# Hybrid decoder layer: the dilated key projection leaves the kernel, and queries meet the transposed key weights and then the raw tokens

## The chip, the cores and the metric

The kernel runs on the 8 cores of one Trainium2 chip. Each core works on its own: nothing is exchanged between cores, and each one returns 64 of the 512 output rows. The time is the device time of the slowest core, in microseconds. The trace used below is that of core 0, the slowest one of the profiled execution.

## The reference, cut to what matters

The layer takes x (512 tokens, 1024 channels). What the change touches is the attention branch: three groups of 8 heads of width 64, with dilations 1, 4 and 16, whose outputs are merged by their softmax denominators.

```
h = rms_norm(x, pre_mix_norm)                    # x * rstd(token) * pre(channel)
q, k, v = (h @ w_in)[... group g, head h ...]    # 64 columns each
s[q, t] = (q . k[t]) * 64**-0.5 + bias[g, h, distance]   # keys t of the same residue, in the window
p = exp(s - max); o = sum(p * v) / sum(p); merged over the groups by their log-sum-exp
```

Beside it stand a gated linear recurrence (HQ, F, I, OG below), sigmoid gates (G), the two branch projections (BH, BA), the output projection (WO), and a gated FFN with a short convolution (U up, D down). A score of groups 1 and 2 can be written in two orders, since k[t] = rstd[t] * sum_c pre[c] x[t, c] Wk[c]:

- first the keys, k = h Wk for all 512 tokens, then q . k
- first u[c] = pre[c] * (Wk[c] . q), a vector over the 1024 channels for each query and head, then sum_c u[c] x[t, c], times rstd[t]

## The kernel before, in words

Each core needs 66 query rows (its 64 tokens and a halo of 2), and keys and values of the tokens before them. The weights come in a stream of 75 units of 1 MB, in the order of `UNITS` (L62 to L71). A unit lands in one of the ring's slots `raw` (4 at first, 11 late in the kernel, when other tiles have died: `EXTRA_SLOTS`, L143), by a load that SyncE issues once the unit that was in the slot before has been used (L452 to L466). SyncE's queue is in order: a load that must wait holds all behind it.

TensorE multiplies in fp32r, and to keep float32's precision each product is made of three: ScalarE rounds a unit to its high part `w_hi` (L549), VectorE subtracts to get the low part `w_lo` (L712), and TensorE does high x high, high x low, low x high (L1016 to L1018). Some units are not split (`whole_weights`, L151): TensorE takes them as plain float32 at once, in two passes, which the trace shows as two MATMUL records for each. These are V1, V2 and half of the U units.

Units that need all past tokens (`PAST`: F, I, K1, K2, K0, V0) are the long ones: K1 and K2 each make 4 tiles of 128 channels x 512 tokens, 48 products for a 1 MB unit. Units that need the 66 query rows alone (HQ, Q0 to Q2, OG, G, WO, U) take 12 products each.

Each engine runs its own in-order list, written out by hand: for every n in `UNITS` it does the unit's own work and then whatever the tables say comes after unit n (`SCORES_AFTER`, `EXP_AFTER`, `TRANSPOSE_AFTER` and so on, L206 to L220). At the top of its step n, ScalarE and VectorE first split the units up to `split_ahead(n)` (L183, L595, L809), and only then read what TensorE has made. ScalarE's split waits for the landing of that unit (L542).

The scores before: VectorE copies the turned queries of a group into `qpad` (L859, L860), TensorE multiplies them with the keys (`scores`, L1260), VectorE adds the bias `table` (`read_scores`, L793). The table is written by 12 DMAs of GpSimd's queue from a scratch line in HBM (L524), issued after the recurrence is done (`o_done`, L518), for its home is shared with tiles of the recurrence. VectorE waits for it at L825 (step K0, half 0). The values of groups 1 and 2 already go the other way round (`values_unit`, L1098): probabilities meet raw tokens `x_tok` (4 matmuls, stationary 128x128, moving 136 columns, L1114), ScalarE and VectorE read half of the result each (`z`, L611 and L912), and 8 matmuls with the unsplit weights follow (stationary 128x64, moving 68 columns, L1123). There are 16 such steps.

Of the kernel before, what the change touches and what calls it, by code (L numbers as in the profile page):

```python
# [30 lines left out]
P = 128  # L31
# [17 lines left out]
QT0 = SEQ - RES * QJ  # L49
# [11 lines left out]
VALUES = ("V1", "V2")  # L61
UNITS = [(n, i) for n in ("F", "I", "HQ", "K1", "Q1", "K2", "Q2", "K0", "Q0", "V0", "OG") for i in range(2)]  # L62
# [11 lines left out]
PAST = ("F", "I", "K1", "K2", "K0", "V0")  # L74
# [16 lines left out]
FILLS = [(n, i) for n, (name, u) in enumerate(UNITS) if name != "D" and name not in VALUES and not (name in HALVES and u % 2 == 0)  # L91
# [34 lines left out]
TURN_BANK = {"HQ": 3, "Q1": 7, "Q2": 7, "Q0": 3, "OG": 3}  # L126
# [15 lines left out]
AFTER_OUT, AFTER_SCORES, AFTER_PAST, AFTER_PV, AFTER_GATES = 14, 22, 27, 42, 47  # L142
EXTRA_SLOTS = {AFTER_OUT: 4, AFTER_OUT + 1: 5, AFTER_PAST: 6, AFTER_SCORES: 7, AFTER_SCORES + 1: 8, AFTER_PV: 9, AFTER_GATES: 10}  # L143
# [3 lines left out]
HI_AFTER_PAST, HI_AFTER_PV = 22, 39  # L147
# [3 lines left out]
def whole_weights(n):  # L151

    return UNITS[n][0] in VALUES or UNITS[n][0] == "U" and UNITS[n][1] % 2 == 1

# [28 lines left out]
def split_ahead(n):  # L183
# [23 lines left out]
HQ_AFTER, STATE_AFTER, INTRA_AFTER, OUT_AFTER = AT["K1", 0], AT["K1", 1], AT["Q1", 0], AT["K2", 0]  # L207
ONORM_AFTER = AT["K2", 1]
# [28 lines left out]
def build(nc, A):  # L237
    ctx = ExitStack()
    with ctx:
# [23 lines left out]
        table_at, near_at = area(HEADS * KEYS * 4), area(HH * NEAR * 4 + 4 * KB + 6 * KB)  # L263
# [15 lines left out]
        K12 = [place(f"K{g}", [P, HH, RES, U], F32, kv_at + 8 * KB * (g - 1)) for g in (1, 2)]  # L279
        x_tok = place("x_tok", [P, RES, DM], F32, kv_at + 16 * KB)  # L280
# [29 lines left out]
        table = place("table", [P, HEADS, KEYS], F32, table_at)  # L310
        PT = place("PT", [P, 2, HEADS, RES, QJ], F32, table_at)
        PT12 = place("PT12", [P, 2, HEADS, RES, QJ], F32, table_at + 4352)
# [6 lines left out]
        qpad = [place(f"qpad{g}", [P, HH, RES, CH], F32, near_at + HH * NEAR * 4 + 4 * KB + 2 * KB * g) for g in range(3)]  # L319
# [55 lines left out]
        def turned_probs(pair, far, b):  # L375

            src = ps[:, LATE_BANKS[pair % 2][far], :].rearrange("p (h b r j) -> p h b r j", h=2, b=2, r=RES)
            return src[:, :, b, :, 0:QJ]
# [39 lines left out]
        tokens_landed, z_done, z_read = sem("tokens_landed"), sem("z_done"), [sem("z_read_act"), sem("z_read_dve")]  # L418
        merged_ready, mt_done, m_hi, m_split = sem("merged_ready"), sem("mt_done"), sem("m_hi"), sem("m_split")
# [24 lines left out]
        TURNED = ("HQ", "Q1", "Q2", "Q0", "OG")  # L444
# [6 lines left out]
        def _(sp):  # L451
            def load(n):  # L452
# [7 lines left out]
                if n == AFTER_SCORES:  # L460
                    sp.wait_ge(scores_done, 2)
# [31 lines left out]
        def _(pool):  # L493
# [24 lines left out]
            pool.wait_ge(o_done, 1)  # L518
            for g in range(3):
                step, width = (RES, NEAR) if g == 0 else (1, U)  # L520
                for r in range(RES):
                    first = LINE_AT[g] + (RES - 1 - r if g == 0 else 0)
                    src = bass.AP(A["lines"].tensor, A["lines"].offset + first, [[step, CH], [LINE, HEADS], [1, width]])
                    pool.dma_start(table[CH * r:CH * (r + 1), :, OFF[g]:OFF[g] + width], src).then_inc(table_landed, 16)  # L524
# [11 lines left out]
        def _(act):  # L536
# [55 lines left out]
            for n in range(N_UNITS):  # L592
# [9 lines left out]
                if n in EXP_AFTER:  # L602
                    act.wait_ge(low_ready, 1)
                    for h in EXP_AFTER[n]:
                        tell(act.activation(S[:, h, :], S[:, h, :], ACT.Exp, bias=low[:, h:h + 1], accum_out=L[:, h:h + 1]),
                             exp_done)
                if name in VALUES:
# [90 lines left out]
        def _(dve):  # L698
# [94 lines left out]
            def read_scores(g):  # L793
                dve.wait_ge(scores_done, {1: 1, 2: 2, 0: 3}[g])
# [3 lines left out]
                banks, each = ((4, 5, 6, 7), 2) if g == 0 else (((4, 5), 4) if g == 1 else ((6, 7), 4))  # L798
                for i, b in enumerate(banks):
                    first = (i // 2 + 4 * (i % 2)) if g == 0 else i  # L800
                    hs = slice(first, first + 2 * each - 1, 2)
                    tell(dve.scalar_tensor_tensor(S[:, hs, cols], ps[:, b, 0:each * width].rearrange("p (h k) -> p h k", h=each),  # L802
                                                  HD ** -0.5, table[:, hs, cols], ALU.mult, ALU.add), scores_read)
                run(dve.tensor_reduce(mx[:, g, :], S[:, :, cols], AX_X, ALU.max))

            for n in range(N_UNITS):
# [4 lines left out]
                if name in ("F", "K1", "K2", "K0"):  # L811
                    for j in range(2):
# [4 lines left out]
                        elif name == "K0":  # L817
                            tell(dve.tensor_tensor(K0[:, 2 * i + j, :], ps[:, b, 0:NEAR], rstd_b[:, NEAR0:], ALU.mult),
                                 fill_read["dve"])
                        else:  # L820
                            tell(dve.tensor_tensor(K12[int(name[1]) - 1][:, 2 * i + j, :, :], residues(ps[:, b, :]),  # L821
# [652 lines left out]
```

## Time and profile before

| what | value |
|---|---|
| time, median of 3 runs | 403.78 us (402.55 to 414.26) |
| profiled execution, its own time | 403.66 us |
| span of its slowest core (core 0) | 401.8 us; the other cores 389.3 to 401.2 |
| PE busy / DVE busy / ACT busy | 351.0 / 277.0 / 188.5 us |
| data moved by the core's DMA | 86.95 MB, 216 GB/s over the span |

The page gives for each engine its busy time and its share of the span. PE is TensorE's matmuls, PEld its weight loads, DVE VectorE, ACT ScalarE, POOL GpSimd, SP SyncE. A second part cuts the span in 40 slices and shows where an engine was idle. The timeline names the wait before an instruction in brackets, with what ended it. The tables of stretches add up an engine's busy time between two moments; where that is less than the stretch, the engine waited.

### The profile page before, as it was taken

How to read it: one execution, taken by the hardware profiler on the slowest of the kernel's cores; microseconds unless marked ns; L12 is line 12 of the kernel's file. 1: busy time of each engine (PE TensorE's matmuls, PEld its weight loads, DVE VectorE, ACT ScalarE, POOL GpSimd, SP SyncE). 2: the span in 40 equal slices, each digit the busy share in tenths (PEclk: the TensorE clock that was granted, in tenths of full speed). 3: DMA queues.
4: the chain of work that ended last, by engine and by line, in shares of the span. 5: the costliest groups of instructions: out<-in, count | busy, mean ns of one | idle time of the engine just before them, and what ended most of it. 6: DMA issues, size and time to landing. Idle time of an engine off the chain costs nothing.

```text
span 401.8 us, 5476 instructions; the slowest of 8 cores (389.3 to 401.8 us)
## 1 busy us (share of the span) xinstructions
PE 351.0 (87%) x2130; PEld 248.5 (62%) x2130; DVE 277.0 (69%) x351; ACT 188.5 (47%) x208; POOL 19.3 (5%) x31
## 2 busy tenths in 40 slices
PE   0688999999999999278986999996879999999972
PEld 0467799788778878168653588853534455545540
DVE  1763999474284362797889645568585799999973
ACT  1780343442150163222997454262354857756731
POOL 0031010000000610000000000020010000000000
PEclk9998899999999999779997899996989999999987
DMA  7971083533350899594697665399988999998000
GB/s 162 277 283 65 1 278 144 162 153 106 104 210 0 249 275 272 226 333 191 216 366 256 212 222 197 107 287 308 364 316 290 307 321 328 344 342 354 2 0 26
DMA packets 13305, 86.95 MB, mean 216 GB/s; under 512 B 1768, under 2 KB 1896, under 8 KB 3680
## 3 DMA queue, kind: packets, MB, share of 16 engines
q1 hardware_dynamic: 12080, 83.56, 61.3%
q0 software_dynamic: 1056, 2.95, 2.9%
q8 instruction: 17, 0.28, 0.3%
q10 hardware_dynamic: 144, 0.10, 0.1%
q14 instruction: 8, 0.07, 0.1%
HBM read 86.31 MB, written 0.28 MB: 216 GB/s over the span
## 4 chain that ended last, share of the span: by engine, by line
PE 59%; DVE 19%; DMA 10%; ACT 6%; issue 3%; POOL 2%; SPq 1%; DVEq 0%; ACTq 0%; POOLq 0%
PE ps L1016 12%; PE ps L1017 12%; PE ps L1018 12%; DVE w_lo L712 9%; PE ps L1158 9%; DMA table<-lines_scratch 6%; PE ps L1114 3%; DMA x_raw<-in_xT 3%; ACT w_hi L549 3%; PE ps L1123 2%; POOL table L524 2%; PE ps L1182 1%; DVE S L802 1%; PE ps L1184 1%; PE ps L1233 1%
## 5 line engine op out<-in xcount | busy, mean ns | idle before, releaser
L712 DVE TENSOR_TENSOR w_lo<-raw,w_hi 128x2048 fp32r<-128x2048 f32 (+1 forms) x60 | 136.5, 2275 | 25.7 <-ACT w_hi L549 22.8
L549 ACT ACTIVATE w_hi<-raw 128x2048 fp32r<-128x2048 f32 x59 | 113.0, 1916 | 30.5 <-DMA raw<-in_stream 16.9
L1016 PE MATMUL ps<-w_hi,act_hi 128*66 128x512 f32 x132 | 57.5, 436 | 9.3 <-DVE w_lo L712 3.5
L1016 PE MATMUL ps<-xw_hi,w_hi 128*128 128x512 f32 (+1 forms) x128 | 49.5, 387 | 15.3 <-DVE w_lo L724 13.8
L1018 PE MATMUL ps<-w_hi,act_lo 128*66 128x512 f32 x132 | 55.0, 416 | 0.0
L1017 PE MATMUL ps<-w_lo,act_hi 128*66 128x512 f32 x132 | 54.9, 416 | 0.0
L1017 PE MATMUL ps<-xw_lo,w_hi 128*128 128x512 f32 (+1 forms) x128 | 48.4, 378 | 0.0
L1018 PE MATMUL ps<-xw_hi,w_lo 128*128 128x512 f32 (+1 forms) x128 | 48.2, 376 | 0.0
L1158 PE MATMUL ps<-raw,h_whole 128*66 128x512 f32 x88 | 39.6, 592 | 0.0
L1016 PEld LDWEIGHTS ps<-xw_hi,w_hi 128*128 128x128 f32 x128 | 25.5, 199 | 20.9 <-issue 14.2
L1016 PEld LDWEIGHTS ps<-w_hi,act_hi 128*66 128x66 f32 x132 | 19.3, 146 | 23.2 <-issue 7.2
L1018 PEld LDWEIGHTS ps<-xw_hi,w_lo 128*128 128x128 f32 x128 | 25.5, 199 | 4.5
L1017 PEld LDWEIGHTS ps<-xw_lo,w_hi 128*128 128x128 f32 x128 | 25.5, 199 | 3.9
L1018 PEld LDWEIGHTS ps<-w_hi,act_lo 128*66 128x66 f32 x132 | 19.3, 146 | 13.8 <-issue 2.5
L1017 PEld LDWEIGHTS ps<-w_lo,act_hi 128*66 128x66 f32 x132 | 19.4, 147 | 12.8 <-issue 3.1
L1016 PE MATMUL ps<-w_hi,xw_hi 128*128 128x256 f32 (+1 forms) x96 | 27.2, 283 | 0.0
L1018 PE MATMUL ps<-w_hi,xw_lo 128*128 128x256 f32 (+1 forms) x96 | 27.1, 282 | 0.0
L1017 PE MATMUL ps<-w_lo,xw_hi 128*128 128x256 f32 (+1 forms) x96 | 27.1, 282 | 0.0
L1158 PEld LDWEIGHTS ps<-raw,h_whole 128*66 128x66 f32 x88 | 11.4, 139 | 19.4 <-issue 19.2
L1182 PE MATMUL ps<-w_lo,a_hl 128*64 128x512 f32 x44 | 20.2, 467 | 3.0 <-DVE a_hl L993 3.0
L821 DVE TENSOR_TENSOR K<-ps,rstd_b 128x512 f32<-128x512 f32 x8 | 8.5, 1065 | 15.3 <-PE ps L1018 15.2
L673 ACT ACTIVATE u_sb<-ps,rs 66x512 f32<-66x512 f32 x11 | 7.5, 685 | 23.0 <-PE ps L1158 22.9
(196 smaller groups left out, 464.3 us busy)
## 6 DMA issues: line engine op xcount, KB each, us to landing
raw<-in_stream SPq DMA_DIRECT2D x74, 1024.0 KB, 8.7
x_raw<-in_xT SPq DMA_DIRECT2D x4, 512.0 KB, 11.1
x_tok<-in_xt SPq DMA_DIRECT2D x1, 2048.0 KB, 12.7
raw<-in_stream SPq DMA_DIRECT2D x2, 512.0 KB, 11.0
table<-lines_scratch POOLq DMA_DIRECT2D x8, 128.0 KB, 20.7
table<-lines_scratch POOLq DMA_DIRECT2D x4, 194.0 KB, 12.4
con<-in_consts SPq DMA_DIRECT2D x1, 338.5 KB, 15.9
w_post<-in_post POOLq DMA_DIRECT2D x1, 264.0 KB, 9.1
```

Source lines behind the costliest of these rows:

```text
L524: pool.dma_start(table[CH * r:CH * (r + 1), :, OFF[g]:OFF[g] + width], src).then_inc(table_landed, 16)
L549: tell(act.activation(w_hi[HI[n]][:, :], raw[SLOT[n]][:, :], ACT.Copy), hi_done)
L673: tell(act.activation(u_sb[u % 2][:, :], fill, ACT.Copy, scale=rs2[:, :]), fill_read["act"])
L712: tell(dve.tensor_tensor(w_lo[SLOT[n]][:, cols], raw[SLOT[n]][:, cols], w_hi[HI[n]][:, cols].bitcast(F32), ALU.subtract), lo_done)
L821: tell(dve.tensor_tensor(K12[int(name[1]) - 1][:, 2 * i + j, :, :], residues(ps[:, b, :]), residues(rstd_b[:, :]), ALU.mult), fill_read["d ...
L1016: pe.matmul(dst, w[0], m[0], start=first and i == 0, stop=False)
L1017: pe.matmul(dst, w[0], m[1], start=False, stop=False)
L1018: ins = pe.matmul(dst, w[1], m[0], start=False, stop=last and i == len(pairs) - 1)
L1114: ins = pe.matmul(z_half(m, r // 2)[:, r % 2, :, :], x_tok[:, r, P * tile:P * (tile + 1)], PT12[:, g, :, r, :], start=True, stop=True)
L1123: ins = pe.matmul(head_values(h), raw[SLOT[n]][:, at + HD * h:at + HD * (h + 1)], z[m % 2][:, h, :, :], start=m == 0 and h < 2, stop=False ...
L1158: ins = pe.matmul(ps[0:QN, bank_of(*FILLS[q]), :], h2_whole[:, k, :], raw[SLOT[n]][:, 512 * k:512 * k + 512], start=False, stop=k == 3)
L1182: ins = pe.matmul(ps[0:OWN, 6 + half, :], a[:, 0:OWN], lo, start=False, stop=False, skip_group_check=True)
```

## The change

K1 and K2 are no longer projected. Their weights come transposed (head rows on partitions, 128 model channels to a block) and are used unsplit. For each of 16 steps (2 groups x 8 blocks of 128 channels), `expand` makes u for all 8 heads (8 plain float32 matmuls, contraction over 64 rows, 128 stationary columns, 68 moving columns), ScalarE and VectorE read half each and scale by `pre`, and `match` multiplies with the raw tokens of each residue, `x_res` (4 plain float32 matmuls, stationary 128x128, moving 136 columns). The scores come out with the keys on partitions, are scaled by rstd (`sT`), and 8 transposes for each group bring them back. The queries stand on 68 partitions where they took 128. The units are reordered; the bias table now lives beside `x_res`, with its DMAs issued as soon as its line is stored, and `x_tok` takes the table's old home and is loaded later. `x_res` is 2 MB of new data.

```diff
-UNITS = [(n, i) for n in ("F", "I", "HQ", "K1", "Q1", "K2", "Q2", "K0", "Q0", "V0", "OG") for i in range(2)]
+KEYS12, VALUES = ("K1", "K2"), ("V1", "V2")
+UNITS = [(n, i) for n in ("F", "I", "HQ", "K0", "Q0", "Q1", "V0", "Q2", "K1", "OG", "K2") for i in range(2)]
-TURN_BANK = {"HQ": 3, "Q1": 7, "Q2": 7, "Q0": 3, "OG": 3}
+TURN_BANK = 3
-AFTER_OUT, AFTER_SCORES, AFTER_PAST, AFTER_PV, AFTER_GATES = 14, 22, 27, 42, 47
+AFTER_OUT, AFTER_PAST, AFTER_KEYS, AFTER_PV, AFTER_GATES = 16, 19, 28, 42, 47
 def whole_weights(n):
-    return UNITS[n][0] in VALUES or UNITS[n][0] == "U" and UNITS[n][1] % 2 == 1
+    return UNITS[n][0] in KEYS12 + VALUES or UNITS[n][0] == "U" and UNITS[n][1] % 2 == 1
 # split_ahead
-    if n < HI_AFTER_PAST - 2:
+    if n <= AT["K1", 1]:
         ahead = 2
     elif n <= AT["G", 5]:
         ahead = 3
-HQ_AFTER, STATE_AFTER, INTRA_AFTER, OUT_AFTER = AT["K1", 0], AT["K1", 1], AT["Q1", 0], AT["K2", 0]
+HQ_AFTER, STATE_AFTER, INTRA_AFTER, OUT_AFTER = AT["K0", 0], AT["K0", 1], AT["Q0", 0], AT["V0", 0]
-Q_AFTER = {AT["K2", 0]: 1, AT["K0", 0]: 2, AT["V0", 0]: 0}
-SCORES_AFTER = {AT["K0", 0]: 1, AT["Q0", 0]: 2, AT["V0", 0]: 0}
-EXP_AFTER = {AT["V0", 1] + i: (2 * i, 2 * i + 1) for i in range(HEADS // 2)}
+Q_AFTER = {AT["Q1", 0]: 0, AT["V0", 0]: 1, AT["K1", 0]: 2}
+SCORES_AFTER = {AT["Q2", 0]: 0, AT["OG", 0]: 1, AT["G", 0]: 2}
+EXP_AFTER = {AT["G", 1] + i: (2 * i, 2 * i + 1) for i in range(HEADS // 2)}
-OG_AFTER, YH_SPLIT = AT["G", 4], AT["G", 5]
-TRANSPOSE_AFTER = {AT["OG", 1] + pair: pair for pair in range(HEADS // 2)}
+OG_AFTER, YH_SPLIT = AT["G", 6], AT["G", 7]
+TRANSPOSE_AFTER = {AT["G", 2] + pair: pair for pair in range(HEADS // 2)}
 # SyncE's loads
             for n in range(2, N_UNITS):
-                if n == AT["K1", 0]:
-                    sp.wait_ge(sum_ready, 1)
+                if n == AT["K0", 0]:
+                    sp.wait_ge(x_split, KC)
+                    sp.wait_ge(sq_done, 2)
+                    sp.dma_start(x_res[:, :, :, :], A["xr"]).then_inc(x_res_landed, 16)
+                if n == AFTER_OUT + 2:
                     sp.dma_start(x_tok[:, :, :], A["xt"]).then_inc(tokens_landed, 16)
 # GpSimd
-            pool.wait_ge(o_done, 1)
...
-                    src = bass.AP(A["lines"].tensor, A["lines"].offset + first, [[step, CH], [LINE, HEADS], [1, width]])
+                    src = bass.AP(A["lines"].tensor, A["lines"].offset + first, [[step, QJ], [LINE, HEADS], [1, width]])
 # ScalarE, and VectorE likewise with expanded(1), by_pairs(.., 1) and residues 2 and 3
+                if name in KEYS12:
+                    for m, (key, half, k) in enumerate(KEY_STEPS):
+                        if (key, half) == (name, i):
+                            act.wait_ge(q_expanded, m + 1)
+                            tell(act.activation(by_pairs(qk[m % 2], 0), expanded(0), ACT.Copy,
+                                                scale=p("pre")[:, 4 * half + k:4 * half + k + 1]), qk_ready[0])
+                    if i:
+                        act.wait_ge(unit_done, done(n))
+                        for r in range(2):
+                            ins = act.activation(sT[:, :, r, :], matched(r), ACT.Copy, scale=rt[:, 4 + r:5 + r])
+                            tell(ins, sT_ready[0]) if r else run(ins)
 # VectorE: the table gets its mask at Q1, half 1
-                if n == AT["K0", 0]:
+                if n == AT["Q1", 1]:
 # TensorE
+            def near_scores():
+                pe.wait_ge(turned_read, TURNED.index("Q0") + 1)
...
+            def keys_unit(n, name, i):
+                def expand(m):
+                    if m % 8 == 0:
+                        pe.wait_ge(turned_read, TURNED.index(f"Q{g}") + 1)
+                        pe.wait_ge(scores_read, 2 + 2 * g)
+                        pe.wait_ge(x_res_landed, 16)
+                    else:
+                        pe.wait_ge(qk_ready[0], m)
+                        pe.wait_ge(qk_ready[1], m)
+                    for h in range(HEADS):
+                        rows = slice(HD * (h % 2), HD * (h % 2) + HD)
+                        at = 512 * (h // 2) + P * KEY_STEPS[m][2]
+                        ins = pe.matmul(expanded(h % 2)[:, h // 2, :, :], raw[SLOT[n]][rows, at:at + P], qpad[g][rows, h // 2, :, :],
+                                        start=True, stop=True)
+                    ins.then_inc(q_expanded, 1)
+                def match(m):
+                    pe.wait_ge(qk_ready[0], m + 1)
+                    pe.wait_ge(qk_ready[1], m + 1)
+                    for r in range(RES):
+                        ins = pe.matmul(matched(r), x_res[:, 4 * KEY_STEPS[m][1] + KEY_STEPS[m][2], r, :], qk[m % 2][:, r, :, :],
+                                        start=m % 8 == 0 and r % 2 == 0, stop=m % 8 == 7 and r % 2 == 1, skip_group_check=True)
+                for m in steps:
+                    expand(m)
+                    if m % 8:
+                        ins = match(m - 1)
+                if i:
+                    ins = match(steps[-1])
+            def turn_scores(g):
+                pe.wait_ge(sT_ready[0], g)
+                pe.wait_ge(sT_ready[1], g)
+                for h in range(HEADS):
+                    ins = pe.transpose(ps[0:QR, 4 + h % 2, U * (h // 2):U * (h // 2 + 1)], sT[:, h, :, :].rearrange("p r j -> p (r j)"), ident)
```

`expanded(odd)` is bank 4 or 5 of PSUM, the same in every step; `matched(r)` lies in banks 6 and 7; `qk` has two buffers.

## Rows read from the trace of the kernel before

**Rows 1.** The page: busy time by engine, and GB/s in 40 slices.
```profile
PE 351.0 (87%) x2130; PEld 248.5 (62%) x2130; DVE 277.0 (69%) x351; ACT 188.5 (47%) x208; POOL 19.3 (5%) x31
GB/s 162 277 283 65 1 278 144 162 153 106 104 210 0 249 275 272 226 333 191 216 366 256 212 222 197 107 287 308 364 316 290 307 321 328 344 342 354 2 0 26
```

**Rows 2.** Stretches, TensorE: from:to, length, matmul busy (records), granted clock, DMA share, GB/s.
```profile
79.62:90.65 11.03, 11.03 (x51) 1.00 0.42 157
102.32:108.56 6.24, 6.24 (x50) 1.00 0.48 168
111.85:114.68 2.83, 2.83 (x20) 1.00 0.55 148
125.93:129.48 3.55, 3.55 (x35) 1.00 0.00 0
146.50:151.84 5.34, 5.34 (x49) 1.00 1.03 274
177.05:182.70 5.65, 5.65 (x49) 1.00 0.99 387
172.95:177.05 4.10, 4.10 (x12) 0.66 1.00 388
217.75:222.90 5.15, 5.15 (x13) 0.50 0.33 126
197.51:211.53 14.02, 12.38 (x70) 1.00 1.00 359
79.62:231.76 152.14, 136.38 (x891) 0.94 0.63 213
```

**Rows 3.** Timeline of TensorE: start, length, what, and the wait before it.
```profile
152.18 1.16 PE L1280 MATMUL ps<-K,qpad 64*32 64x128 f32 x64
...
167.92 1.96 PE L1280 MATMUL ps<-K,qpad 64*32 64x128 f32 x64 [6.26 <-DVE qpad L860]
...
184.67 1.59 PE L1276 MATMUL ps<-K,qpad 64*128 64x194 f32 x16 [1.56 <-DVE qpad L860]
...
201.90 1.09 PE L1297 MATMUL ps<-con,S 128*128 128x128 f32 x8 [0.60 <-DVE S L898]
```

**Rows 4.** The chain that ended last, around the table: start, length, what.
```profile
136.68 25.94 DMA table<-lines_scratch
```

**Rows 5.** The same chain, one step of the values.
```profile
234.93 1.13 PE ps L1114 x8
236.05 0.62 PE ps L1123 x16
```

**Rows 6.** Page: the splits (count, busy us, mean ns, idle before).
```profile
L712 DVE TENSOR_TENSOR w_lo<-raw,w_hi 128x2048 fp32r<-128x2048 f32 (+1 forms) x60 | 136.5, 2275 | 25.7 <-ACT w_hi L549 22.8
L549 ACT ACTIVATE w_hi<-raw 128x2048 fp32r<-128x2048 f32 x59 | 113.0, 1916 | 30.5 <-DMA raw<-in_stream 16.9
```

**Rows 7.** Timeline of SyncE: the loads of units 12 and 13.
```profile
111.57 3.63 SPq L466 DMA_DIRECT2D raw<-in_stream  x2
```

**Rows 8.** Timeline of ScalarE: splits that waited for a landing.
```profile
117.51 1.92 ACT L549 ACTIVATE w_hi<-raw 128x2048 fp32r<-128x2048 f32 x1 [1.89 <-DMA raw<-in_stream]
...
154.03 1.92 ACT L549 ACTIVATE w_hi<-raw 128x2048 fp32r<-128x2048 f32 x1 [3.60 <-DMA raw<-in_stream]
...
159.46 1.92 ACT L549 ACTIVATE w_hi<-raw 128x2048 fp32r<-128x2048 f32 x1 [3.50 <-DMA raw<-in_stream]
```

**Rows 9.** Timeline of VectorE: score reads, maxima, and the OG silu.
```profile
167.90 1.42 DVE L802 SCALAR_TENSOR_TENSOR S<-ps,table 128x512 f32<-128x512 f32 x2
...
186.37 2.35 DVE L802 SCALAR_TENSOR_TENSOR S<-ps,table 128x388 f32<-128x388 f32 x4 [1.76 <-PE ps L1276]
188.76 1.77 DVE L804 TENSOR_REDUCE mx<-S 128x8 f32<-128x1552 f32 x1
...
215.43 1.49 DVE L783 TENSOR_SCALAR sl<-ps,og_scale 66x128 f32<-66x128 f32 x4
216.96 0.69 DVE L784 SCALAR_TENSOR_TENSOR sl<-th,sl 66x512 f32<-66x512 f32 x1
```

More of the change, by code:

```diff
@@ L48 @@
 QJ = 17
-QT0 = SEQ - RES * QJ
+QR = RES * QJ
+QT0 = SEQ - QR
 NEAR = P + QN
@@ L87, in done @@
     return sum(parts_of(m) for m in range(n)) + (parts_of(n) if i is None else i + 1)
-FILLS = [(n, i) for n, (name, u) in enumerate(UNITS) if name != "D" and name not in VALUES and not (name in HALVES and u % 2 == 0)
+FILLS = [(n, i) for n, (name, u) in enumerate(UNITS) if name != "D" and name not in KEYS12 + VALUES and not (name in HALVES and u % 2 == 0)
          for i in range(parts_of(n))]
@@ L278, in build @@
         x_sq = place("x_sq", [P, KC, SEQ], F32, kv_at + 16 * KB)
-        K12 = [place(f"K{g}", [P, HH, RES, U], F32, kv_at + 8 * KB * (g - 1)) for g in (1, 2)]
-        x_tok = place("x_tok", [P, RES, DM], F32, kv_at + 16 * KB)
+        x_res = place("x_res", [P, KC, RES, U], F32, kv_at)
+        table = place("table", [P, HEADS, KEYS], F32, kv_at + 16 * KB)
+        PT = place("PT", [P, 2, HEADS, RES, QJ], F32, kv_at + 16 * KB)
+        PT12 = place("PT12", [P, 2, HEADS, RES, QJ], F32, kv_at + 16 * KB + 4352)
         HF = place("HF", [P, HH, SEQ], F32, hg_at)
@@ L309, in build @@
         suffix = place("suffix", [P, CHUNK0], F32, table_at + 6 * KB + 1536 + 1056)
-        table = place("table", [P, HEADS, KEYS], F32, table_at)
-        PT = place("PT", [P, 2, HEADS, RES, QJ], F32, table_at)
-        PT12 = place("PT12", [P, 2, HEADS, RES, QJ], F32, table_at + 4352)
+        x_tok = place("x_tok", [P, RES, DM], F32, table_at)
         x2 = place("x2", [QN, DM], F32, table_at + 4352)
@@ L318, in build @@
         V0 = place("V0", [P, 2, 512], F32, near_at + HH * NEAR * 4)
-        qpad = [place(f"qpad{g}", [P, HH, RES, CH], F32, near_at + HH * NEAR * 4 + 4 * KB + 2 * KB * g) for g in range(3)]
+        qpad = [place(f"qpad{g}", [P, HH, RES, QJ], F32, near_at + HH * NEAR * 4 + 4 * KB + 4 * HH * QR * g) for g in range(3)]
+        qk = [place(f"qk{i}", [P, RES, HEADS, QJ], F32, at) for i, at in
+              enumerate((xw_at + 24 * KB, near_at + HH * NEAR * 4 + 4 * KB + 12 * HH * QR))]
+        sT = place("sT", [P, HEADS, RES, QJ], F32, xw_at + 24 * KB + 4 * HEADS * QR)
         z = [place(f"z{i}", [P, HEADS, RES, QJ], F32, near_at + HH * NEAR * 4 + 4 * KB + 2176 * i) for i in range(2)]
@@ L816, in _ @@
                             tell(dve.tensor_tensor(HF[:, 2 * i + j, :], ps[:, b, :], rstd_b[:, :], ALU.mult), fill_read["dve"])
[L817 removed]
+                        else:
                             tell(dve.tensor_tensor(K0[:, 2 * i + j, :], ps[:, b, 0:NEAR], rstd_b[:, NEAR0:], ALU.mult),
                                  fill_read["dve"])
[L820 to L823 removed]
+                if name in KEYS12:
+                    for m, (key, half, k) in enumerate(KEY_STEPS):
+                        if (key, half) == (name, i):
+                            dve.wait_ge(q_expanded, m + 1)
+                            tell(dve.tensor_scalar(by_pairs(qk[m % 2], 1), expanded(1), p("pre")[:, 4 * half + k:4 * half + k + 1],
+                                                   None, ALU.mult), qk_ready[1])
+                    if i:
+                        dve.wait_ge(unit_done, done(n))
+                        for r in range(2, 4):
+                            ins = dve.tensor_scalar(sT[:, :, r, :], matched(r), rt[:, 4 + r:5 + r], None, ALU.mult)
+                            tell(ins, sT_ready[1]) if r == 3 else run(ins)
+                if n == AT["Q1", 1]:
                     dve.wait_ge(table_landed, 12 * 16)
[L826 removed]
+                    tell(dve.tensor_tensor(table[0:QR, :, :], table[0:QR, :, :],
+                                           c("keys")[0:QR].unsqueeze(1).to_broadcast([QR, HEADS, KEYS]), ALU.add), table_ready)
                 if name == "F":
@@ L856, in _ @@
                     dve.wait_ge(turned, at)
-                    src = per_query(TURN_BANK[f"Q{g}"], HH)
-                    for t in range(HH):
-                        run(dve.tensor_copy(qpad[g][:, t, :, 0:QJ - 1], residues(src[:, t, HALO:])[:, :, ::-1]))
+                    src = per_query(TURN_BANK, HH)
+                    run(dve.tensor_copy(qpad[g][:, :, :, 0:QJ - 1], src[:, :, HALO:].rearrange("p t (u r) -> p t r u", r=RES)[:, :, :, ::-1]))
                     tell(dve.tensor_copy(qpad[g][:, :, RES - HALO:, QJ - 1], src[:, :, 0:HALO]), turned_read)
@@ L1427, in stream @@
             u = w_in[:, start[name] + 256 * i:start[name] + 256 * (i + 1)]
+        elif name in KEYS12:
+            u = w_in[half, start[name]:start[name] + 512].T
         elif name in start:
```

118 lines of the change are left out of this document (60 added, 58 removed).

## The prediction

> **What bounds the kernel now.** I read the busy times first [rows 1]: TensorE is busy for 351.0 of 401.8 us, no other engine for over 277, and the transfers run at 316 to 366 GB/s in many slices, at 65 to 210 in others. So TensorE sets the pace, but not alone: where it idles, something is late. The stretches [rows 2] place this. From 79.62 us (end of HQ) to 231.76 us (first step of the values) lie all parts that the change touches, 152.1 us with 136.4 of matmuls, so 15.8 us of waits. Outside it the two kernels do the same work in the same order. The waits' names are in TensorE's timeline [rows 3]: 6.26 us for `qpad`, because VectorE stood at the bias table, whose DMAs took 25.9 us of the chain [rows 4]; then 3.07 behind a split (step Q0, half 1), 1.56, three of about half a microsecond between the probabilities' transposes, and 3.23 before G4. Two units after such waits ran partly at a granted clock of 0.66 and 0.50 (0.50 is 1.2 GHz, 1.00 is 2.4 GHz) and took 4.10 and 5.15 us instead of 2.83 [rows 2]: 1.3 + 2.3 = 3.6 us more.
>
> **Work that goes.** One K unit (K1, half 0) is 48 products in 11.03 us [rows 2]; there are four such: 44.1. The small score groups go: 1.16 and 1.96, 3.1 in all [rows 3]. Their splits on ScalarE and VectorE (1.92 and 2.28 us each [rows 6]) and VectorE's key reads also go; that is worth nothing by itself, since the stretch is not theirs, except where they stand ahead of something (below). Queries on 68 instead of 128 partitions: nothing on VectorE and ScalarE, whose instructions are as long in the free dimension as before; I keep the durations.
>
> **Work that comes.** A step is `expand` and `match`. `match` is the value step's first half with the same shapes: 1.13 us [rows 5]. `expand` has no twin. Its 16 records have 68 moving columns and load 128 stationary ones. The K0 unit shows what a 128-column load costs: 48 products of 194 columns in 5.34 us, 0.111 each [rows 2], where 194 columns at 2.4 GHz are 0.081; the load sets that pace. Two heads lie on different halves of the rows. The near scores [rows 3] are 16 such half-height records with 128-column loads in 1.59 us; loads one after another would need 16 x 0.111 = 1.78, so the two of a pair overlap. A pair of `expand` is then load-bound at 0.111, eight pairs 0.89 us. The step is 1.13 + 0.89 = 2.02. Bounds: the value step's own 1.13 + 0.62 = 1.75 [rows 5] below, where loads are half as wide; above, 1.13 + 16 x 0.111 = 2.91, loads not overlapping at all. I take 2.02, as its nearest row is the half-height one. 16 steps are 32.3. The read of `expanded` is not double-buffered: it needs a read like `z` (about 0.5 us) and two hand-overs, and `match` of the step before, 1.13, hides it; were that cover gone it would cost some 0.7 a step. Turning the scores back is 8 transposes for each group, like 1.09 [rows 3]: 2.2. Together 34.5.
>
> The Trainium skill, in "TensorEngine Tiling (Array Packing)", Key Properties, says that a change of tiling mode drains TensorE. Each step changes mode twice, between half-height and full-height. The values' step also changes mode twice and its 1.13 and 0.62 include that, so by this the sum stays; were a change to half height dearer by 0.2 us, 16 steps would give 3 us more, inside the bounds above.
>
> **Old waits.** The wait at the table goes: its DMAs are issued at about 60 us, beside light traffic, and even the 25.9 us of rows 4 lands them before VectorE asks for them at about 113. Of 15.8 us the half-microsecond waits between transposes stay (0.6 + 0.6 + 0.45). So 14.1 go, and 3.6 of slow clock.
>
> **New waits.** I lay the new order out from 79.6. K0 2 x 5.34 with 0.7 of turns, the states 6.24, Q0 and Q1 4 x 2.83 and 0.6, V0's first half 5.65, recurrence 3.55 [rows 2]: `o_done` at 118.8. No split is late up to there: the closest is V0's, whose unit is issued at 100 (Q0, half 0, done), lands 5.9 us later like unit 12 before (111.57 to 117.5 [rows 7, 8]) and is split 4.2 later, at 110, where TensorE comes at about 109.5. TensorE goes on with V0's second half, Q2, the near scores, and is through with Q2 at 132.1.
>
> At `o_done` SyncE issues K1's two units, then `x_tok` (2 MB), then OG's first unit. That unit is the fifth megabyte: 5.9 for the first, and 1.05 MB at 340 GB/s, 3.1 us, for each of four more [rows 1]: landed at 137.1. `split_ahead` is 2, and K1 and K2 are unsplit, so at step Q2, half 0, ScalarE and VectorE want just this unit, and **VectorE has its split ahead of the near scores' reads**. `expand` of K1 must wait for those reads (its banks). So: ScalarE 1.92, VectorE 2.28, four reads 2.35 [rows 6, 9]: 143.9, and TensorE has waited 11.8. Then VectorE takes the maximum (1.77) and the next OG split (2.28) before it reads the first `expanded`: the second `expand` starts at 148.7, after 3.8 more. Behind the wait on ScalarE stands Q2's read, whose turn comes only after K1's first half: harmless.
>
> The same pattern returns, smaller. After K1 (165.7) the look-ahead is 3, and VectorE splits two G units (ScalarE's first split begins at 166.4; done 173) before it reads group 1's scores (1.42): K2's `expand` waits 2.0 beyond OG's second half; a maximum (about 1.2, by 1024 columns to the 1552 of rows 9), another split and the read come before the second `expand`: 3.3. After K2 (195.4) group 2's reads, maximum, three small ones, the silu (1.49 + 0.69 [rows 9] and a small scale ahead) and a split come before the first probabilities: pair 0 is turned at 208.6 where TensorE is there at 204.9: 3.7. In sum 11.8 + 3.8 + 2.0 + 3.3 + 3.7 = 24.6. After three of these the clock is low again, at the mean of the two measured surcharges, 1.8 each: 5.4. From pair 0 on the pattern is the one of before, 14.02 for its first part [rows 2].
>
> **Sum.** -44.1 - 3.1 - 14.1 - 3.6 + 34.5 + 24.6 + 5.4 = -0.4 us for the stretch. After it the splits, transfers and ring slots follow TensorE as before: the loads of the values' and later units are issued when their slots' units end, at the same distance, and the 2 MB more lie inside stretches of light traffic. So 403.66 - 0.4 = **403 us**; the profiled execution is 0.1 below the median of the runs, which changes nothing.
>
> **Rivals.**
> *Faster*: the burst after `o_done` lands at 366 GB/s (1.1 us less), steps go like the values' (1.75: 4.3 less), and the clock hardly falls (5.4 less), since short matmuls run between the waits. That is 392. For it: steps of the same build ran at full clock through the values; against it: the waits here are 11.8 and 3.8, longer than the 3.07 and 3.23 that did bring the clock down.
> The Trainium skill's "DMA: Bandwidth & Descriptors", Specifications, puts a core's HBM limit at about 358 GB/s; by that figure, as an estimate, the fifth megabyte lands 0.7 us earlier and the time is 402.5. The slices of 354 to 366 GB/s agree with it.
> *Slower*: the paired loads of `expand` do not overlap, since the moving part is a third of the near scores' 194 columns. The step is then 2.91, TensorE-bound, 16 x 0.89 = 14 more: 417. It decides from 2.52 a step on (8 us). Against it: the 1.59 of the near scores.
> *Slower by the transfer*: the burst goes as the units did beside the table, 5.4 us apart (154.03 to 159.46 [rows 8]): 9 more at Q2, 412. The table's many small packets have landed by then, so I doubt it.
> *The change does not do what it says*, that is, TensorE's lighter work is not lighter in time because the stream feeds it no faster: the 20 MB from `o_done` on need 62 us at 340 GB/s, TensorE takes over 110 for them. Excluded, but for the one burst.
>
> **Chances.** The forecast's own case (time within a few us of 403) 0.55, the faster rival 0.22, the unoverlapped loads 0.12, the slow burst 0.08, mixes of bad terms 0.03. The range reaches from near the faster rival to the slow burst: 393 to 413. 2% is 8 us, about what a measurement tells from no change. Faster by over that: 0.23; within: 0.57; slower: 0.20.
>
> **What would show it.** In the new profile: PE idle 10 to 14 us ahead of the first `expand`, released by VectorE's score reads, with ScalarE's OG split waiting for `raw` from DMA just before; steps of about 2.0 us in K1 and K2; no wait at the table; two idle spots at the start of K2 and one before the first probability transposes; the values starting at 231 to 232. The forecast is wrong if OG's unit lands before 130 or the steps take 1.7 or 2.5.

## The result: 445 us, ten per cent slower

| | before | after |
|---|---|---|
| median of four runs, us | 403.7 (402.6 to 414.3) | 444.6 (443.4 to 452.3) |
| profiled execution, us | 403.7 | 445.4 |
| spans of the cores, us | 389.3 to 401.8 | 431.6 to 443.5 |

The ratio is 1.101, with a 95% interval of 1.096 to 1.106. The forecast was 403, with a range of 393 to 413, so time and range both missed. In some executions, of the kernel before too, a few cores run at a lower clock than the rest (here cores 6 and 7, with a mean of 0.82 and 0.83 against 0.86 to 0.87), so ratios and their intervals leave out the executions that this lengthened, and the stages are read on undisturbed cores.

From the page of the kernel after (core 6), the rows that answer to [rows 1] and the groups of the new steps:

```profile
PE 383.4 (86%) x2210; PEld 282.3 (64%) x2210; DVE 266.6 (60%) x350; ACT 190.1 (43%) x224; POOL 28.5 (6%) x31
PEclk9976788888867755576557899999798999999988
...
L1325 PE MATMUL ps<-qpad,raw 64*128 64x68 f32 x256 | 31.4, 421 | 19.1 <-DVE S L834 14.1
...
L1333 PE MATMUL ps<-qk,x_res 128*128 128x136 f32 x128 | 33.7, 447 | 0.0
```

TensorE has 32 us more of busy time on this core (26 on core 5) with 44 us of K units gone, and the granted clock sinks to 5 to 7 tenths in the middle. Core 5 (span 442.7) shows each stage apart. Columns as in [rows 2]:

```profile
80.35:128.26 47.91, 43.80 (x318) 0.91 0.60 194
128.26:144.28 16.02, 16.02 (x98) 0.84 0.84 262
144.28:156.15 11.87, 0.00 (x0) 0.62 0.98 347
156.15:190.81 34.66, 32.08 (x197) 0.50 0.17 64
190.81:197.81 7.00, 7.00 (x34) 0.95 0.78 269
197.81:234.09 36.28, 30.78 (x194) 0.55 0.18 64
234.09:267.18 33.09, 28.19 (x143) 0.92 0.85 301
267.18:442.72 175.54, 154.49 (x885) 0.94 0.67 233
```

The stages are K0 to the recurrence's output, then V0's second half to Q2, the wait, K1, OG, K2, G, and values to end. K1 and K2 are filled with matmuls (32.1 of 34.7 us, 30.8 of 36.3), move 64 GB/s, and still run at 0.50 and 0.55. Every core shows it: from 159 to 237 us TensorE is busy for 70 to 73 of 77.9 us on all eight, at 0.57 to 0.64. Its timeline (core 5, columns as in [rows 3]):

```profile
90.26 0.70 PE L1232 MATMUL ps<-con,sl 66*128 66x66 f32 x4 [3.31 <-DVE sl L816]
...
156.15 1.98 PE L1325 MATMUL ps<-qpad,raw 64*128 64x68 f32 x16 [11.88 <-DVE S L834]
160.71 1.98 PE L1325 MATMUL ps<-qpad,raw 64*128 64x68 f32 x16 [2.58 <-DVE qk L856]
162.62 2.18 PE L1333 MATMUL ps<-qk,x_res 128*128 128x136 f32 x8
164.72 1.98 PE L1325 MATMUL ps<-qpad,raw 64*128 64x68 f32 x16
166.63 2.18 PE L1333 MATMUL ps<-qk,x_res 128*128 128x136 f32 x8
...
200.42 1.11 PE L1325 MATMUL ps<-qpad,raw 64*128 64x68 f32 x16 [2.61 <-DVE S L834]
204.43 1.98 PE L1325 MATMUL ps<-qpad,raw 64*128 64x68 f32 x16 [2.89 <-DVE qk L856]
...
248.44 0.71 PE L1367 MATMUL ps<-con,S 68*128 68x68 f32 x8 [4.08 <-DVE S L938]
...
272.12 0.69 PE L1163 MATMUL ps<-z,raw 128*64 128x68 f32 x16 [2.93 <-DVE z L952]
```

The first wait, 11.9 us here, is 8.7 to 14.4 on the eight cores. From one `expand` to the next (160.71 to 164.72) a step takes 4.01 us, with no wait inside. The `expand` at 200.42 still ran at full clock: the same 16 records took 1.11 us instead of 1.98. And VectorE ahead of the first `expand`, in the order that was forecast (the OG split, four near-score reads, the maximum, a split, the first read of `expanded`):

```profile
151.23 2.29 DVE L744 TENSOR_TENSOR w_lo<-raw,w_hi 128x2048 fp32r<-128x2048 f32 x1 [13.41 <-ACT w_hi L570]
153.56 2.34 DVE L834 SCALAR_TENSOR_TENSOR S<-ps,table 68x388 f32<-68x388 f32 x4
...
160.06 0.50 DVE L856 TENSOR_SCALAR qk<-ps,par 128x272 f32<-128x272 f32 x1
```

The Trainium skill, "TensorE: Matmul & The Clock Gate", Part 1, says that the gate sets the clock by how busy the engine has recently been. By that rule the steps behind the waits would have come back to 2.4 GHz and taken about 2.0 us. Here the trace does not agree: the steps took 4.0 us, back to back, to the end of K1 and again to the end of K2.

### The profile page after: what moved, and what is told of

It reads as the page before. It is cut to its first block, busy times and chain, and to the rows that moved or that the text cites. A ratio compares the mean times of both kernels' runs of the same rounds, so it can differ in the third digit from the quotient of the medians.

```text
span 443.5 us, 5702 instructions; the slowest of 8 cores (431.6 to 443.5 us)
## 1 busy us (share of the span) xinstructions
PE 383.4 (86%) x2210; PEld 282.3 (64%) x2210; DVE 266.6 (60%) x350; ACT 190.1 (43%) x224; POOL 28.5 (6%) x31
## 4 chain that ended last, share of the span: by engine, by line
PE 62%; DVE 17%; DMA 12%; ACT 5%; issue 1%; SPq 1%; DVEq 0%; ACTq 0%
DMA raw<-in_stream 10%; PE ps L1056 9%; DVE w_lo L744 9%; PE ps L1057 9%; PE ps L1058 9%; PE ps L1198 8%; PE ps L1333 7%; PE ps L1325 6%; PE ps L1154 4%; ACT w_hi L570 3%; DMA x_raw<-in_xT 2%; PE ps L1163 2%; PE ps L1269 1%; PE ps L1222 1%; DVE S L834 1%
## 5 line engine op out<-in xcount | busy, mean ns | idle before, releaser
L744 DVE TENSOR_TENSOR w_lo<-raw,w_hi 128x2048 fp32r<-128x2048 f32 (+1 forms) x56 | 127.3, 2273 | 42.7 <-ACT w_hi L570 41.2
L1325 PE MATMUL ps<-qpad,raw 64*128 64x68 f32 x256 | 31.4, 421 | 19.1 <-DVE S L834 14.1
L1325 PEld LDWEIGHTS ps<-qpad,raw 64*128 64x128 f32 x256 | 28.4, 321 | 23.2 <-issue 23.1
L1056 PE MATMUL ps<-xw_hi,w_hi 128*128 128x512 f32 (+1 forms) x64 | 25.6, 400 | 13.2 <-DVE w_lo L756 11.9
L856 DVE TENSOR_SCALAR qk<-ps,par 128x272 f32<-128x272 f32 x16 | 8.0, 501 | 44.6 <-PE ps L1325 44.5
L1333 PE MATMUL ps<-qk,x_res 128*128 128x136 f32 x128 | 33.7, 447 | 0.0
L1333 PEld LDWEIGHTS ps<-qk,x_res 128*128 128x128 f32 x128 | 29.3, 328 | 1.7
L1058 PE MATMUL ps<-xw_hi,w_lo 128*128 128x512 f32 (+1 forms) x64 | 25.0, 390 | 0.0
L1057 PE MATMUL ps<-xw_lo,w_hi 128*128 128x512 f32 (+1 forms) x64 | 24.9, 389 | 0.0
L1056 PEld LDWEIGHTS ps<-xw_hi,w_hi 128*128 128x128 f32 x64 | 15.0, 234 | 15.5 <-issue 12.4
```

The lines of the kernel that those rows point to most:

```text
L744: tell(dve.tensor_tensor(w_lo[SLOT[n]][:, cols], raw[SLOT[n]][:, cols], w_hi[HI[n]][:, cols].bitcast(F32), ALU.subtract), lo_done)
L856: tell(dve.tensor_scalar(by_pairs(qk[m % 2], 1), expanded(1), p("pre")[:, 4 * half + k:4 * half + k + 1], None, ALU.mult), qk_ready[1])
L1056: pe.matmul(dst, w[0], m[0], start=first and i == 0, stop=False)
L1057: pe.matmul(dst, w[0], m[1], start=False, stop=False)
L1058: ins = pe.matmul(dst, w[1], m[0], start=False, stop=last and i == len(pairs) - 1)
L1325: ins = pe.matmul(expanded(h % 2)[:, h // 2, :, :], raw[SLOT[n]][rows, at:at + P], qpad[g][rows, h // 2, :, :], start=True, stop=True)
```

## The experiments

Theory **form**: products that use 64 of the 128 rows do not bring the clock up, however close they follow each other. Theory **entry**: the clock fell in the waits, and the stream keeps whatever clock it enters with. All runs were timed beside the kernel before on the same chip, and the ratios are to it.

### OG's splits between the key steps

```diff
+SPLIT_AFTER_STEP = {1: AT["OG", 0], 3: AT["OG", 1]}
 # ScalarE and VectorE, behind their read of step m; no longer ahead of read_scores(0)
+    if m in SPLIT_AFTER_STEP: high_until / low_until(SPLIT_AFTER_STEP[m])
```

> Edit: the two high/low splits of OG's units are made between the first key steps (after steps 1 and 3) instead of ahead of the near-score reads, on both engines. All else is the changed kernel. Both theories: the wait of 11 to 12 us ahead of the first `expand` falls to 2 to 5 us (only the four near-score reads of 1.13 us are left), so K1's steps start right behind Q2's dense unit. Theory `entry` (the clock fell in that wait, and this stream keeps whatever clock it enters with): K1's 8 steps take about 2.0 us each at a granted clock of 1.00, and the kernel is 8 + 16 = 24 us shorter, about 420 us. Theory `form` (key steps do not hold TensorE at 2.4 GHz however busy it is): the granted clock falls to 0.50 within K1's steps, most of them stay at 4.0 us, and the kernel gains the wait alone, about 435 us.

437.5 us (431.4 to 442.2, six runs, of which the ratio uses the two lowest, 431.4 and 434.3), ratio 1.071 (1.055 to 1.087). The total is what *form* said, but the trace does not decide. Core 5, stretches of TensorE:

```profile
142.50:146.90 4.40, 4.40 (x48) 1.00 0.99 298
146.90:152.47 5.57, 0.01 (x2) 0.66 0.98 337
152.47:174.89 22.42, 22.42 (x133) 0.50 0.37 141
```

The first steps run at 1.00 (`expand` 1.11 us). Then OG's first unit, behind the token load, is not there, its split stops VectorE, and the clock falls in a wait of 5.6 us. It stays at 0.50 for the 22 us of unbroken steps that follow. So the 11.9 us wait had cost its own time too: this edit gave 12 us by the ratios, 7 by the medians of all runs.

### `expand` over 128 rows

```diff
-for h in range(HEADS):      # 8 products, 64 rows x 68 columns
-    pe.matmul(expanded(h % 2)[:, h // 2], raw[SLOT[n]][rows, at:at + P], qpad[g][rows, h // 2])
+for pair in range(HH):      # 4 products, 128 rows x 136 columns, zeros off the diagonal
+    pe.matmul(pair_out(pair), raw[SLOT[n]][:, at:at + P], qpad[g][:, pair, :, :, :])
```

> Edit: `expand` contracts over all 128 rows: four products of 128 rows x 136 columns per step, against queries padded with zeros (two heads side by side), in place of eight of 64 rows x 68 columns; ScalarE and VectorE read heads 0 to 3 and 4 to 7. The same products, in another form, about the same time at a given clock (4 x 272 cycles against 8 x 136 in pairs). Theory `form`: with full height the stream brings the clock back to 1.00 within a few steps after each wait, steps come to 2.0 to 2.3 us, and K1 plus K2 shorten by 20 to 30 us: about 418 us. Theory `entry`: the steps stay at about 4.0 us at 0.50, because the wait ahead of them is as it was: 440 to 448 us.

419.7 us (414.0 to 431.5, five runs, of which the ratio uses the three lowest), ratio 1.032 (1.015 to 1.049). The waits are as they were (11.4 and 2.4 us, then 2.9 and 2.8 on core 5). In K1:

```profile
158.90:163.00 4.10, 4.06 (x18) 0.50 0.00 0
163.00:176.15 13.15, 12.74 (x108) 0.99 0.24 82
```

It enters at 0.50 and **comes back to 1.00 among its own steps**, which then take 1.92 us. That excludes *entry* for full-height products: the form alone gave 25 us by the medians, 28 by the ratios.

### Both

> Both edits together (splits of OG's units between the key steps, and `expand` over 128 rows). Theory `form`: waits gone and clock at 1.00 in most steps, about 408 us. Theory `entry`: K1 at full clock as with the first edit alone, K2 as far as it is entered at full clock, about 418 us; the same as the first edit alone.

413.3 us (412.3 to 420.2, five runs), ratio 1.023 (1.015 to 1.031). Between the two figures; waits of 4.5 and 2.8 us inside K1 (OG's unit still landed at 147 us) and 2.9 and 1.9 at K2 were left.

### Rows or columns

> Edit against the run with `expand` over 128 rows: eight products of 128 rows x 68 columns a step (zero-padded queries) in place of four of 128 x 136. It has the column count of the changed kernel's `expand` and the row count of the other. If it is the rows (64 of 128 in use) that keep TensorE at 1.2 GHz, the clock comes back to 1.00 as with 136 columns, and a step takes 2.0 to 2.9 us, by whether 16 loads of 128 columns at 0.11 us fit beside the products. If it is the short moving side, the granted clock stays at 0.50 in K1 and K2 and a step takes 4 us or more.

434.6 us, one execution. The clock comes back with narrow products of full height (core 5):

```profile
152.00:164.00 12.00, 11.85 (x56) 0.51 0.06 18
164.00:178.35 14.35, 14.21 (x126) 1.00 0.21 75
```

A step at 1.00 takes 2.7 to 3.1 us against 1.92: `expand` alone takes 1.9 us for its 16 records, 0.12 each, where the half-height ones, loaded in pairs, take 1.11. So narrow products do not keep the clock down for good when they have full height, as the half-height ones did. They are not without effect: on all eight cores the clock took longer to come back than with 136 columns, on core 5 12 us of nearly gapless work against 4.

### Fewer `expand`s

> Leaves work out: in all steps but the first of K1 and of K2, `expand` makes two of its eight products (heads 6 and 7); `match` is whole. The waits ahead of the steps are as in the changed kernel, so the steps are entered at 1.2 GHz. Theory `form` (the half-height products are what keeps the clock low): with mostly full-height products of 136 columns the granted clock comes back to 1.00 in the steps, unless the waits for the reads of `expand`'s result (about 0.6 us each step) now break the stream. Theory `entry` or any theory by which the whole mix is too light: the clock stays at 0.50 and a step takes about 2.7 us (0.25 x 1.98 + 2.18).

422.1 us, one execution. On core 5 the clock was at 0.50 at the start of K1's steps and at 1.00 from 167 us on, inside K1, with a step of 1.5 us:

```profile
162.00:167.00 5.00, 4.97 (x24) 0.53 0.00 0
167.00:175.68 8.68, 8.67 (x74) 1.00 0.33 124
```

With a quarter of the half-height products the mix does climb.

### The same on the value steps

```diff
-x_tok[:, r, P * tile:P * (tile + 1)], PT12[:, g, :, r, :]
+x_tok[0:HD, r, P * tile:P * (tile + 1)], PT12[0:HD, g, :, r, :]
-raw[SLOT[n]][:, at + HD * h:at + HD * (h + 1)], z[m % 2][:, h, :, :]
+raw[SLOT[n]][0:HD, at + HD * h:at + HD * (h + 1)], z[m % 2][0:HD, h, :, :]
```

> Leaves work out: in the changed kernel's value steps (V1, V2) every product of `weigh_tokens` and `project` contracts over rows 0 to 63 only; count, columns, reads and order are as they were. Theory `form` (products over 64 rows do not keep the clock up): the value steps, which run at a granted clock of 1.00 and take 1.75 us now, fall to 0.50 and about 3.5 us, so that the stage grows by 20 to 28 us; the key steps stay as they are. If the rows make no difference, the value stage stays at 1.00 and its time does not change by more than 3 us.

466.2 us, one execution, 21 us over the kernel after. The value steps in the kernel after, right behind their wait of 2.9 us and further on, and then in this one (all core 5):

```profile
272.12:277.20 5.08, 5.08 (x50) 0.66 0.01 3
277.00:300.00 23.00, 22.77 (x355) 1.00 0.40 139
```

```profile
273.00:325.00 52.00, 52.00 (x394) 0.50 0.25 90
```

In the kernel after the clock falls behind the wait at the first step and is back after 5 us. With the rows halved, and a wait of 2.7 us in the same place, it stays at 1.2 GHz through the whole stage, on all eight cores, until the full products of BH bring it back. The effect does not belong to `expand`.

### The waits: loads

```diff
-if n == AT["K0", 0]:   # x_res
+if n == AT["Q1", 0]:
-if n == AFTER_OUT + 2: # x_tok
+if n == AT["G", 0]:
+pool.wait_ge(unit_done, done(AT["K0", 0]))   # ahead of the table's twelve transfers
```

> Edit of the changed kernel: loads alone. The residue load goes behind unit 9's load, the table's twelve transfers wait for K0's first unit, the token load goes behind K2's loads. If the wait ahead of the HQ turn (3.3 us on core 5, 7.8 on core 3) came from unit 7 landing late behind the table's transfers and the residue load, it falls below 1.5 us and the recurrence's output is done 3 to 6 us earlier; and with OG's first unit landing some 6 us earlier (no 2 MB token load ahead of it) the wait of 11.9 us ahead of the first `expand` falls to 5 to 7 us. The steps stay at 4.0 us at 0.50. About 434 us. If the wait stays, the late landing has another cause.

463.7 us, one execution: a miss. The HQ turn's wait went (none on core 0, 0.6 us on core 5), but the table's transfers, held back, were issued from 85 to 131 us and landed up to 32 us after issue. VectorE stood 36 us at the table's mask (core 5) and TensorE 23 to 32 on the eight cores. In the kernel after they were issued at 59.5 to 89.9, and no engine waited for them. The half-split version below was first run with the same mistake:

> A version built from what the first runs showed: `expand` over 128 rows; the splits of OG0, OG1, G0, G1 and G2 cut into halves (ScalarE 1024 columns, VectorE 1024 columns) and put one a step between the key steps of K1 and K2 instead of ahead of them; the token load moved behind the loads of K2; the residue load moved behind unit 9's load, and the table's transfers held until K0's first unit is done. If the waits of K1 and K2 stood in the order of the splits and in the late landing of OG's units, the waits of 1.1, 4.5, 2.8, 2.9 and 1.9 us of the run with both edits fall to below 3 us in all, the granted clock stays at 1.00 in nearly all key steps of 2.0 us, the HQ turn no longer waits 5 us, and the kernel takes 392 to 400 us. Rival: the half splits delay the reads of `expand`'s result and every step grows to 2.6 us or more: about 408 us.

425.1 us (423.8 to 425.8, four runs), with 12 to 31 us of that one wait (25 on core 5); but its key steps took 1.92 us at 1.00, and its waits were 1.1 and 0.8 in K1 and 0.8 in K2.

> As the version with half splits between the key steps, with one thing put back: the table's twelve transfers go out as early as in the changed kernel (they took 46 us behind the other loads when they were held back, and the table's mask waited for them until 153 us). From that run's own stretches: first `expand` at about 143 us instead of 169, then 72.8 us to the first value step, then 170 to 175 us: 388 to 396 us, faster than the kernel before. Rival: the residue load behind unit 9 still delays unit 10 and V0, or the table is still late: 400 us.

**394.1 us** (392.6 to 394.9, four runs), ratio **0.974** (0.969 to 0.979): faster than both kernels. OG's first unit, with no token load ahead of it, landed 12.9 us after its issue (core 5) instead of 19.2. The residue load's price is not gone, only moved: the HQ turn waits 0 to 2.6 us (0.8 to 7.8 in the kernel after), but a unit of Q1 waits up to 8.4, on core 5, for a weight load that landed 22.8 us after its issue. Core 5, K1 and K2:

```profile
143.29:158.86 15.57, 14.78 (x124) 1.00 0.99 331
...
167.23:181.60 14.37, 14.37 (x120) 1.00 0.45 168
```

> The version with the early table and with the four transposes of the softmax's pairs each one G unit later (behind G3 to G6), and OG's turn behind G7. If the wait of 4.1 us ahead of the first pair (exponentials and their scaling not done) is only a matter of order, it goes, and the slow clock after it: 3 to 6 us shorter than the version it is built on. Rival: the wait moves to the first value step, which needs all pairs turned (one copy of 0.6 us and its read behind it): no more than 1 us gained.

393.7 us (391.4 to 396.7): no difference. The 4.1 us wait became 2.7 ahead of a G unit, then 0.9 and 1.1 us, some smaller ones, and 3.4 instead of 2.9 at the first value step (core 5), as its rival had it.

### The same order, 64 rows

> The same with the one difference that `expand` is the changed kernel's, eight products of 64 rows x 68 columns. The waits are gone, the stream is entered at 2.4 GHz and TensorE stays busy. Theory `form`: the granted clock falls within K1 and within K2 and stays at 0.50, steps of 4.0 us for most of the 16; 25 to 30 us longer than the run it is compared with: about 418 us. If the waits had been needed for the clock to fall, both take the same time.

Both theories as I had put them fail here. The profiled execution took 393.7 us, with every core at 1.00 through K1 and K2 (core 5):

```profile
140.78:156.93 16.15, 16.15 (x180) 1.00 1.01 341
163.54:181.33 17.79, 17.02 (x194) 1.00 0.47 165
```

A step takes 2.16 us. The same steps with 64 rows, and then with 128 in the early-table version (both core 5):

```profile
142.94 1.11 PE L1356 MATMUL ps<-qpad,raw 64*128 64x68 f32 x16
143.98 1.20 PE L1364 MATMUL ps<-qk,x_res 128*128 128x136 f32 x8
145.11 1.11 PE L1356 MATMUL ps<-qpad,raw 64*128 64x68 f32 x16
```

```profile
145.22 1.16 PE L1365 MATMUL ps<-qpad,raw 128*128 128x136 f32 x8
146.22 1.09 PE L1372 MATMUL ps<-qk,x_res 128*128 128x136 f32 x8
147.15 1.16 PE L1365 MATMUL ps<-qpad,raw 128*128 128x136 f32 x8
```

Three further executions took 412.3, 414.8 and 418.9, with one or two cores 20 to 27 us longer at a mean clock of 0.88 to 0.90. Half-height products can hold 2.4 GHz when they enter at it. The third theory, **holds, but does not climb**, was put to a test in which TensorE is made to wait in the middle of K1, with 128 and with 64 rows:

> The version with `expand` over 128 rows and the early table (394 us), with a wait put into the middle of K1's steps: VectorE repeats a reduction of 1.76 us four times (its result is not used) between its reads of steps 3 and 4, so TensorE stands still some 6 us behind step 4's `expand`. By every theory the granted clock falls in or behind that wait. If 128 rows bring it back, it is 1.00 again within some 10 to 15 us, K2's steps take 1.9 us, and the kernel is 6 us of wait and 3 to 8 us of slow clock longer: 400 to 408 us.

> The same wait in the version whose `expand` is the changed kernel's (64 rows). That version without the wait held 1.00 through all of K1 and K2 on every core of its profiled execution (391.8 us), so the first theory (64 rows make the clock fall by themselves) is wrong as it stood. Second theory, `holds but does not climb`: the clock falls in the wait, the last three or four steps of K1 stay at 0.50 and take 4.0 us, OG's two units of 12 full products bring it back to 1.00, and K2's steps then run at 1.00 in 2.2 us: 6 + 8 + 2 us longer, about 408 us, with the slow stretch ending in OG and not in the steps. Rival: once fallen, K2 is at 0.50 too (as in the changed kernel, where two waits stood at K2's start): 425 us or more.

406.1 and 415.2 us, one execution each. Core 0 with 128 rows: before the wait of 8.0 us, behind it, and the rest of K1:

```profile
145.00:153.00 8.00, 8.00 (x68) 1.00 1.02 341
161.08:165.00 3.92, 3.92 (x17) 0.50 0.38 155
165.00:169.79 4.79, 4.79 (x41) 0.96 0.02 3
```

Core 0 with 64 rows: before the wait of 6.9 us, behind it to the end of K1, and in K2:

```profile
139.07:148.06 8.99, 8.98 (x100) 1.00 1.04 322
154.94:168.53 13.59, 13.59 (x81) 0.50 0.04 14
177.49:189.00 11.51, 11.51 (x132) 1.00 0.45 178
```

With 128 rows the clock is back among K1's steps on all eight cores. With 64 it is back only with OG's full products, on all eight (on core 5 it had fallen before the added wait), and K2, entered at 1.00, holds it. The last run was to see in which stretch a core loses the clock without that wait:

> The same kernel as the half-split version with `expand` over 64 rows, once more, to see in which stretch a core loses time: of four executions one took 393.7 us and three 412 to 419 us, in which one or two of the eight cores were 20 to 27 us longer than the rest at a granted clock of 0.88 to 0.90. Theory `holds but does not climb`: on such a core the clock falls at one point and then stays at 0.50 until the next dense unit (OG or G), 8 to 14 steps at twice the time; the other cores run K1 and K2 at 1.00. The version with 128 rows had no such execution in four (392.6 to 394.9 us).

415.9 us (396.3 to 421.2, three runs). In the profiled one (421.2) five cores held 1.00 all through; cores 1 and 5 lost it in K1 and again in K2, core 7 in K1. Core 1:

```profile
148.63:176.40 27.77, 27.77 (x166) 0.51 0.57 198
176.40:185.86 9.46, 8.69 (x67) 1.00 0.62 229
185.90:213.21 27.31, 27.31 (x162) 0.51 0.22 74
```

The fall in K1, inside the second step:

```profile
147.59 1.11 PE L1356 MATMUL ps<-qpad,raw 64*128 64x68 f32 x16 [0.98 <-DVE qk L884]
148.63 1.99 PE L1364 MATMUL ps<-qk,x_res 128*128 128x136 f32 x8
```

Its only waits there were 0.98 us ahead of the second step and 0.77 in K2, and other cores had the same. So the stream of 64 rows can lose the clock behind a pause of under 1 us, and why some cores lose it and others not stays open. Of the seven executions of this version five had such cores, while none of the four with 128 rows had (392.6 to 394.9 us) and the kernel before stayed between 402.7 and 408.2 in its twelve executions beside them; only one of the five was profiled.

## Why the prediction was wrong

**Right**: the stage that decides, and most of the waits. Forecast 11.8, 3.8, 2.0, 3.3 and 3.7 us; measured on core 5 11.9, 2.6, 2.6, 2.9 and 4.1, each released as named. That the first is so near is luck: OG's unit landed 2.5 us later than forecast, and TensorE, part of the way at low clock (0.84), needed 16.0 us for V0's second half and Q2 instead of 13.3. The wait at the table went. The loads of a pair do overlap: at full clock 16 records take 1.11 us (0.89 forecast) and a step 2.16. Changing to half height had a price as well: from the start of `match` to the next `expand` it is 1.13 us with 64 rows and 0.93 with 128, the 0.2 us a step (3 us in all) that the prediction named and left out of its sum. No run separates the change from the shape.

**The step that failed** is the price of the 16 steps, put at 2.02 us each where nearly all took 4.02, together with the three surcharges of 1.8 for slow clock. Both rest on one assumption, that a busy stream comes back to 2.4 GHz by itself. I took it from rows of full-height products: the surcharges from dense units, the full clock from the value steps. The waits that I forecast did bring the clock down, and this stream could not raise it. 16 x (4.02 - 2.02) is 32 us. What K1 and K2 took beyond my layout is 26.3 of the 41 us missed, because the layout already held two of the surcharges, one wait in K1 was 1.2 us shorter, and K2's first `expand` still ran at full clock. I counted "steps of the same build ran at full clock" for the faster rival, but the build differs in just this, 64 rows against 128. No rival had the low clock lasting a whole stage.

Stage by stage against my layout (core 5): the first `expand` 156.2 instead of 143.9, 12.3; K1 34.7 instead of 21.8, 12.9; OG 0.2; K2 with its first wait 36.3 instead of 22.9, 13.4; from there to the values 3.0 less; from the values on 5.5 more. The sum, 41.3, is the difference of the spans, 442.7 to 401.4. Of the 12.3 us, 8.7 lie ahead of the recurrence's output, 2.5 are the later landing of OG's unit, and 1.1 are spread.

**Smaller misses.** "No split is late up to there" was wrong: unit 7 (K0, second half) was issued at 74 us and landed at 84, and HQ's silu stands behind its split on VectorE, so the HQ turn waited 3.3 us. K0's second half then took 8.1 instead of 5.3, most of it at low clock. V0's split was late too, by 0.8 us. (My own terms up to the recurrence's output add up to 118.3, not 118.8.) I had priced the table's early transfers and the residue load beside light traffic and not asked which loads share that time. OG's unit landed 20.8 us after the recurrence's output, not 18.3. "From pair 0 on the pattern is the one of before" was wrong the other way: from there to the values it took 18.7 us, where the layout had 22.8. And "After it the splits, transfers and ring slots follow TensorE as before" was wrong by 5.5 us: the first value step waited 2.9 us for VectorE's read instead of 0.5, with slow clock behind it (0.66 for 5.1 us). The limit of about 358 GB/s that the prediction took from the Trainium skill's "DMA: Bandwidth & Descriptors", Specifications, is passed by the 387 and 388 GB/s of two stretches of 6 and 4 us in [rows 2], so the slices of 354 to 366 do not bear it out.

Of the 41 us, the form with the order left alone gives 25 to 28 (445 to 420), and with order and loads mended the low clock in K1 and K2 is gone from most cores, though in five of seven executions at least one core was still some 20 us or more behind the rest. The two are not additive: each of them alone takes away most of the low clock.

## What to carry to other kernels

Price TensorE's time at either clock, and ask of each new stage not only how busy it is but whether its products use all rows: here streams in which half or nearly all of the time went to products of 64 rows, busy without a gap, did not leave 1.2 GHz once they were at it. Two half-height products that run side by side can be written as one full-height product against zero-padded data in the same time (1.16 us and 1.11 for eight heads, and a step of 1.92 us against 2.16), and that form recovers from waits. Where that can't be, enter the stage at full clock and put no work ahead of its reads: the look-ahead splits, cut in halves and placed one a step, left waits of 2.6 us in K1 and K2, where placed ahead, with a late unit under them, they left 20. That is no guarantee, as the five slower executions with 64 rows show.

## What was not expected of the hardware

- The granted clock stayed at 0.50 through 20 to 50 us of gapless matmuls with 64 rows (key steps of 4.0 us, whose `match` has 128 rows; value steps, 52 us), on all cores, and came back within the next stretch of 128-row products each time.
- The key steps with 64 rows, entered at 1.00, can hold it: 8 of 8 cores in one profiled execution, 5 of 8 in another.
- Twelve transfers of small packets took 30 us of issue when started at 60 us and 46 us when started at 85 beside the weights' loads, up to 32 us from issue to landing; nothing in their size (68 to 103 KB each) tells that.
